# Where twenty modulation chunks are worked: from the differential attention to the GLA levels and the retention heads

### What is the reference?

```python
D_MODEL, SEQ, CTX_LEN, DEPTH = 1024, 256, 256, 2        # float32
for layer in range(DEPTH):
    need_ctx = layer < DEPTH - 1
    mod_l = cond_l @ w_mod[layer] + b_mod[layer]        # w_mod[layer]: (1024, 6144)
    mod_c = cond_c @ w_mod[layer] + b_mod[layer]
    sh1, sc1, gt1, sh2, sc2, gt2 = jnp.split(mod, 6, axis=-1)      # for latent and context
    hl = modulate(rms_norm(x, g_pre_mix[layer]), sh1_l, sc1_l)     # the same for the context
    m_l, m_c = token_mixers(hl, hc, ...)    # retention, gated linear attention (GLA), differential attention
    x = x + gt1_l * rms_norm(m_l, g_post_mix[layer])
    hl2 = modulate(rms_norm(x, g_pre_ffn[layer]), sh2_l, sc2_l)
    f = moe_ffn(tokens, ...)                # 64 experts, top 6, one shared expert
    x = x + gt2_l * rms_norm(f, g_post_ffn[layer])
return x                                    # the latent stream alone
```

### What does the change do?

All twenty chunks keep their order but stand elsewhere. Layer 0 works twelve: at levels 0, 1, 2, 4, 5, 6 and 7, at the cross step and after each retention head's scores (chunks 4 to 11 of layer 0, then 0 to 3 of layer 1). Layer 1 works its other eight: at levels 0, 3 and 6, at the cross step and at the four heads. In both layers the differential attention has none. The gains and the flat vectors are then made once a layer, in unit 1 of its differential attention. `mod_turned` of every chunk after the first four takes its PSUM bank from pool `l` (bank 6).

```diff
--- before.py
+++ after.py
@@ -296,7 +296,21 @@
                     self.eng.wait_ge(self.s, self.n)
 
         BOOT_MODS = [(0, i) for i in range(4)]
-        LATER_MODS = [(0, i) for i in range(4, 12)] + [(n, i) for n in range(1, DEPTH) for i in range(12)]
+        NV = len(LEVELS) + 1
+        PLACES = [("level", v) for v in range(NV)] + [("cross", 0)] + [("head", h) for h in range(4)]
+        WORK = [{}, {}]
+        WORK[0].update(zip([("level", v) for v in (0, 1, 2, 4, 5, 6, 7)] + PLACES[NV:],
+                           [(0, i) for i in range(4, 12)] + [(1, i) for i in range(4)]))
+        WORK[1].update(zip([("level", v) for v in (0, 3, 6)] + PLACES[NV:], [(1, i) for i in range(4, 12)]))
+        LATER_MODS = [WORK[n][p] for n in range(DEPTH) for p in PLACES if p in WORK[n]]
+
+        def work_at(l, kind, at):
+
+            return WORK[l].get((kind, at))
+
+        def work_ahead(l, kind, at):
+
+            return WORK[l].get(PLACES[PLACES.index((kind, at)) - 1]) if (kind, at) != PLACES[0] else None
 
         def turned_before(eng, n, i):
 
@@ -325,7 +339,7 @@
 
             return [("mod", n, i) for n, i in (BOOT_MODS if l == 0 else [])] + \
                 [("in", l, i) for i in range(len(IN_LOADS))] + \
-                [("mod", n, i) for n, i in (LATER_MODS if l == 0 else [])] + \
+                [("mod",) + WORK[l][p] for p in PLACES if p in WORK[l]] + \
                 [("out", l, 0), ("out", l, 1), ("sh", l, 0)]
 
         def placed(l):
@@ -400,10 +414,17 @@
                         last = mm(b[32 * g:32 * g + 32, :], cnd[:, k, :], w[:, k, :], start=(k < 4), stop=(k >= 4))
                     done(last, ("modp", n, i))
 
+                def mod_step(kind, at):
+
+                    if work_at(l, kind, at):
+                        mod_rows(l, *work_at(l, kind, at))
+                    if work_ahead(l, kind, at):
+                        mod_turned(*work_ahead(l, kind, at))
+
                 def mod_turned(n, i):
 
                     taken(pe, ("modp", n, i))
-                    b = bank_of(pe, ("modt", n, i), "l" if n == 0 and (n, i) not in BOOT_MODS else "g")
+                    b = bank_of(pe, ("modt", n, i), "g" if (n, i) in BOOT_MODS else "l")
                     r = slice(i % 2 * 64, i % 2 * 64 + 64)
                     for c in range(KO):
                         last = mm(b[r, 2 * c:2 * c + 2], modb(n, i)[:, c * 64:(c + 1) * 64], const("pick"), start=True, stop=True)
@@ -522,17 +543,13 @@
                     done(last, ("S", l, p))
                 NL = len(LEVELS) + 1
                 for v in range(NL):
-                    if l == 0:
-                        mod_rows(0, *LATER_MODS[v])
-                        if v:
-                            mod_turned(*LATER_MODS[v - 1])
+                    mod_step("level", v)
                     pe.wait_ge(sem(f"gla_qk{l}"), v + 1)
                     buf = QKb[v % 2]
                     gla_scores(v, lambda r, t: buf[r, 0, t * P:(t + 1) * P],
                                lambda r, t: buf[r, 1, t * P:(t + 1) * P], own if v < NL - 1 else other)
 
-                if l == 0:
-                    mod_turned(*LATER_MODS[NL - 1])
+                mod_step("cross", 0)
                 pe.wait_ge(sem(f"gla_qk{l}"), NL + 1)
                 buf = QKb[NL % 2]
                 bs = [bank_of(pe, ("gs", l, "x", h)) for h in range(4)]
@@ -592,6 +609,7 @@
                         n = SEQ if kt < 2 else ntok
                         done(mm(b[:, 0:n], qk[r, RK, kt * P:(kt + 1) * P], qk[r, RQ, 0:n], start=True, stop=True),
                              ("rs", l, h, kt))
+                    mod_step("head", h)
                 for t in range(TILES):
                     taken(pe, ("v", l, 0, t))
                     for h in range(4):
@@ -605,6 +623,7 @@
                             last = mm(b[half * 64:(half + 1) * 64, 0:w], vv[:, 0, kt, h * 64:(h + 1) * 64], ratt(h, kt)[:, 0:w],
                                       start=(n == 0), stop=(n == 3))
                     done(last, ("oT", l, 0, pr))
+                mod_turned(*work_at(l, "head", 3))
                 turned_back(0, "or")
 
 
@@ -660,10 +679,6 @@
                         last = tr(b[:, n * P:(n + 1) * P], tmp[:, (u % 2) * 1024:(u % 2) * 1024 + 512][:, n * P:(n + 1) * P], ident)
                     done(last, ("wt", l, u))
 
-                    if l + 1 < DEPTH and u < 12:
-                        mod_rows(l, l + 1, u)
-                    if l + 1 < DEPTH and 0 < u <= 12:
-                        mod_turned(l + 1, u - 1)
                     if h == 1 and t >= 2:
                         mix_T(t - 2)
                     if u:
@@ -1187,8 +1202,8 @@
                         decay(E[:, 6 * P:7 * P], 2, False, -1.0, BB[:, 2 * P:2 * P + 1])
                         last = decay(E[:, 7 * P:8 * P], 3, False, -1.0, st[:, 381:382])
                     last.then_inc(sem("gla_exp"), 1)
-                    if l == 0 and n:
-                        mod_copy(*LATER_MODS[n - 1])
+                    if n and work_at(l, "level", n - 1):
+                        mod_copy(*work_at(l, "level", n - 1))
                 def read_outT(i):
                     for pr in range(2):
                         key = ("oT", l, i, pr)
@@ -1213,6 +1228,8 @@
                     A(E4[:, 1, :], tmp[:, 512:1024], ACT.Exp, scale=lgb)
                     A(E4[:, 2, :], dist, ACT.Exp, scale=lgf, bias=c256f)
                     A(E4[:, 3, :], dist, ACT.Exp, scale=nlb, bias=c256b).then_inc(sem(f"ret_E{l}"), 1)
+                    mod_copy(*work_ahead(l, "head", h))
+                mod_copy(*work_at(l, "head", 3))
                 read_outT(0)
                 for t in range(nt):
                     copy(mix[:, t, 0:256], product(act, ("or", l, t))[:, 0:256], ("or", l, t))
@@ -1273,8 +1290,6 @@
                 for u, (t, h) in enumerate(units):
                     if u + 1 < len(units):
                         exps(u + 1)
-                    if l + 1 < DEPTH and 1 <= u <= 12:
-                        mod_copy(l + 1, u - 1)
                     nk = TOK if t < 2 else CTX
                     key = ("wt", l, u)
                     b = product(act, key)
@@ -1432,11 +1447,11 @@
                         taken(dve, ("modt", n, 2 * j + 1))
                         gain = vec[:, n, {SC1: 0, GT1: 1, SC2: 2, GT2: 3}[j], :].unsqueeze(2).to_broadcast([P, KO, 2])
                         last = STT(mods[:, n, j], mods[:, n, j], 1.0 if j in (SC1, SC2) else 0.0, gain, ALU.add, ALU.mult)
-                    last.then_inc(sem(f"{name}{n}"), 1)
+                    last.then_inc(sem(name), 1)
 
                 def vectors_flat(n):
 
-                    dve.wait_ge(sem(f"{'modded' if n else 'gained'}{n}"), 1)
+                    dve.wait_ge(sem("gained"), n + 1)
                     V.tensor_copy(modg[:, :].rearrange("p (j s k) -> p j s k", j=3, s=2),
                                   mods[:, n, GT1:SC2 + 1].rearrange("p j k s -> p j s k")).then_inc(sem("modg_ready"), 1)
 
@@ -1450,7 +1465,7 @@
                     mod_column(0, len(BOOT_MODS) - 1)
                     taken(dve, ("modt", 0, 0))
                     taken(dve, ("modt", 0, 1))
-                    mod_gains(0, (SC1,), "modded")
+                    mod_gains(0, (SC1,), "modded0")
                     normalised(0, 2)
                     normalised(0, 3)
                     boot(dve)
@@ -1533,14 +1548,10 @@
                                                       masks[:, v, :].unsqueeze(1).to_broadcast([P, nt, P]), data), key)
                         else:
                             release(V.tensor_copy(atto[:, h, 0:nt, :], data), key)
-                    if l == 0 and v:
-                        mod_column(*LATER_MODS[v - 1])
-                if l == 0:
-                    mod_column(*LATER_MODS[NL - 1])
-                    taken(dve, ("modt", 0, 2 * SH2))
-                    taken(dve, ("modt", 0, 2 * SH2 + 1))
-                    mod_gains(0, (GT1, SC2, GT2), "gained")
-                    vectors_flat(0)
+                    if work_ahead(l, "level", v):
+                        mod_column(*work_ahead(l, "level", v))
+                if work_ahead(l, "cross", 0):
+                    mod_column(*work_ahead(l, "cross", 0))
                 for h in range(4):
                     key = ("gs", l, "x", h)
                     b = product(dve, key)
@@ -1573,6 +1584,7 @@
                             at = 1024 + (kt - 2) * 512
                             ins = TT(ratt(h, kt)[:, 0:ntok], b[:, 0:ntok], tmp[:, at:at + ntok], ALU.mult)
                         release(ins, key)
+                    mod_column(*work_ahead(l, "head", h))
 
                 units = [(t, h) for t in range(nt) for h in range(4)]
 
@@ -1632,17 +1644,21 @@
                     p1 = tmp[:, (u % 2) * 1024 + 512:(u % 2) * 1024 + 512 + nk]
                     link(TS(p1, p1, st[:, o + 7:o + 8], None, ALU.mult))
```

(20 more changed lines are left out.)

### What did one profiled run look like?

The page is one execution under the profiler, slowest core; times in us unless marked ns, Lnnn a source line. Parts: engine busy times, 40 slices in busy tenths (PEclk is TensorE's granted clock), DMA queues, the critical chain, the costliest instruction groups (busy, mean ns, idle before and its releaser), DMA issues.

```text
span 2096.0 us, 22625 instructions
## 1 busy us (share of the span) xinstructions
PE 1700.7 (81%) x7898; PEld 816.9 (39%) x7898; DVE 510.7 (24%) x1144; ACT 449.9 (21%) x880; POOL 214.6 (10%) x366
## 2 busy tenths in 40 slices
PE   5999877889989888888786499768887777878783
PEld 2444453446633333333233265444632332323331
DVE  1001355547411110111001701365610100001014
ACT  2311234534111111111111411334211111111111
POOL 0000300000011111111111000200011111111110
PEclk8999878989999999999999699869998999989897
DMA  9212453845299899999987412103689999999963
GB/s 347 78 40 81 172 190 135 312 167 211 80 407 417 351 417 418 384 417 405 417 360 270 162 42 94 67 0 124 249 348 416 414 404 409 403 405 375 412 266 141
DMA packets 144217, 566.28 MB, mean 270 GB/s; under 512 B 25178, under 2 KB 25892, under 8 KB 108708
## 3 DMA queue, kind: packets, MB, share of 16 engines
q1 hardware_dynamic: 121684, 524.61, 63.4%
q0 software_dynamic: 22464, 40.94, 5.2%
q10 hardware_dynamic: 16, 0.00, 0.0%
HBM read 614.72 MB, written 41.99 MB: 313 GB/s over the span
## 4 chain that ended last, share of the span: by engine, by line
PE 52%; DMA 30%; DVE 8%; ACT 4%; issue 3%; SPq 3%; POOL 0%; DVEq 0%; POOLq 0%; ACTq 0%
DMA wreg<-in_w_exp_up 25%; PE bank L855 18%; PE bank L424 8%; PE bank L430 7%; PE bank L716 4%; PE bank L876 4%; DMA wreg<-in_w_mod 3%; SPq L1004 2%; PE bank L400 2%; DVE areg L1866 1%; PE bank L745 1%; PE bank L843 1%; DMA vreg<-in_w_mod 1%; PE bank L409 1%; PE bank L753 1%
## 5 line engine op out<-in xcount | busy, mean ns | idle before, releaser
L855 PE MATMUL bank<-wreg,hreg 128*64 128x512 f32 x1152 | 291.8, 664 | 92.1 <-DMA wreg<-in_w_exp_up 89.5
L855 PE MATMUL bank<-qkreg,hreg 128*64 128x512 f32 x576 | 269.8, 624 | 46.4 <-issue 46.4
L855 PE MATMUL bank<-vreg,hreg 128*64 128x512 f32 x576 | 270.4, 625 | 0.0
L855 PEld LDWEIGHTS bank<-wreg,hreg 128*64 128x64 f32 x1152 | 95.1, 153 | 285.6 <-issue 285.6
L1821 DVE TENSOR_TENSOR tmp<-tmp,bank 128x256 f32<-128x256 f32 x72 | 30.3, 421 | 696.2 <-ACT tmp L1353 696.2
L1353 ACT ACTIVATE tmp<-bank 128x256 f32<-128x256 f32 x72 | 27.7, 385 | 650.2 <-PE bank L855 650.2
L855 PEld LDWEIGHTS bank<-qkreg,hreg 128*64 128x64 f32 x576 | 80.6, 144 | 215.3 <-issue 214.1
L424 PE MATMUL bank<-hreg,wreg 128*128 128x512 f32 (+2 forms) x416 | 159.8, 543 | 0.0
L430 PE MATMUL bank<-wreg,hreg 128*128 128x512 f32 (+1 forms) x384 | 158.5, 573 | 0.8 <-ACT hreg L1094 0.8
L876 PE MATMUL bank<-wreg,tmp 128*64 128x512 f32 x576 | 131.5, 597 | 24.0 <-issue 22.7
L876 PE MATMUL bank<-qkreg,tmp 128*64 128x512 f32 x288 | 130.3, 595 | 24.3 <-issue 24.3
(11 more groups left out here) (271 smaller groups left out, 1786.5 us busy)
## 6 DMA issues: line engine op xcount, KB each, us to landing
wreg<-in_w_exp_gate SPq DMA_DIRECT2D x72, 1024.0 KB
wreg<-in_w_exp_up SPq DMA_DIRECT2D x72, 1024.0 KB
wreg<-in_w_exp_down SPq DMA_DIRECT2D x72, 1024.0 KB
wreg<-in_w_mod SPq DMA_DIRECT2D x22, 2048.0 KB, 9.8
qkreg<-in_w_exp_gate SPq DMA_DIRECT2D x36, 1024.0 KB
qkreg<-in_w_exp_up SPq DMA_DIRECT2D x36, 1024.0 KB
qkreg<-in_w_exp_down SPq DMA_DIRECT2D x36, 1024.0 KB
vreg<-in_w_exp_gate SPq DMA_DIRECT2D x36, 1024.0 KB
```

The source lines that it names most:

```text
L855: last = mm(bank[2 + h][i * SLOTS:(i + 1) * SLOTS, :].rearrange("p (a n) -> p a n", a=2), xT[:, k, i * SLOTS:(i + 1) * SLOTS], w[i][:, :, ...
```

### What were the times without the change?

| | |
|---|---|
| time, median of three runs | 2099.92 us (2085.35 to 2104.05) |
| the profiled execution's own time / its span | 2097.83 us / 2096.0 us |
| granted TensorE clock, mean | 0.907 of full speed |
| PE, DVE, ACT, POOL busy | 1700.7, 510.7, 449.9, 214.6 us |
| chain that ended last | PE 52%, DMA 30%, DVE 8%, ACT 4% |
| DMA wreg<-in_w_mod in that chain | 3% of the span |

### Faster or slower?

The kernel now needs 0.8% less time.

The changed kernel takes 2080.86 us (median of seven runs, 2071.99 to 2085.84) against 2098.87 us for the kernel before (seven runs, 2085.35 to 2104.05): a ratio of 0.992 with a 95% interval of 0.9899 to 0.994, about 18 us faster. Its profiled execution took 2077.62 us, with a span of 2075.8 us.

The account below looks back on a forecast made before the run. Modulation weight loads were taken to bound layer 0's differential attention. Terms of -31 - 2 + 3 + 12 = -18 us led from 2099.9 to about 2082 us, range 2065 to 2098 us.

Parts of the forecast that it names:

- -2 us in its levels: Layer 0's levels: load pace about kept, one chunk goes from level 3 to the cross step, counted as 2 us gained.
- +3 us at its heads: Layer 0's retention heads: the last chunk rows and turning stand partly on the path, 3 us lost.
- +12 us in layer 1: Layer 1 takes eight chunks: 9 us lost in the levels, which had none, and 3 us at the heads.
- the main term: Layer 0's differential attention without chunks: 100.5 us falls to 66 to 70 us, about 31 us off.
- The reason given for the main term: Layer 0's differential attention: modulation weight loads bound it, as two slots let only two loads run ahead; 8.33 us wait shown.
- four chunks there hide for the most part: Layer 0's retention heads, bound by ScalarE and VectorE in turn: four chunks mostly hide there, with 3 us lost.
- The way to the slower side: Late loads stall every engine: 12 us more at layer 0's heads, 20 in layer 1, about 2114 us; slower by over 1%: 0.08.

### Why was the prediction right?

The forecast was 2082 us, by -31 us in layer 0's differential attention, -2 us in its levels, +3 us at its heads and +12 us in layer 1; measured were 2080.86 us. The time and the size of the main term held. The reason given for the main term held only in part, and the sizes of two smaller terms missed in opposite directions: layer 0's heads lost 4.9 us more than forecast, layer 1 lost 3.2 us less. That the sum came within about 1 us is luck in part, the more so as single executions of the changed kernel differ by up to 14 us.

**The main cause.** Taking twelve modulation chunks out of layer 0's differential attention shortened that stage from 100.5 to 69.4 us, 31.1 us, and it outweighs the 7.9 us given back at layer 0's heads and 8.8 us in layer 1. A chunk is eight row matmuls and eight small matmuls that turn their result, with a copy on ScalarE and an addition on VectorE; with twelve of them gone TensorE's busy time fell by 31.4 us (80.16 to 48.78 us) and its idle time stayed (20.4 and 20.6 us). The size had been worked out from layer 1's stage, which has no chunk and takes 38.4 us for its eight units, plus 28 to 32 us for layer 0's eight shorter units and two more tiles: 66 to 70 us. That way of sizing needs no view on what held the stage before, which is why it held in spite of the next point. The shorter units and tiles took 31.0 us, inside the estimate; that the forecast of 31 us then matched to a tenth is luck, since the estimate allowed 30 to 34 us.

**The reason given for it was half right.** The prediction said that the loads of the modulation weights bound the stage. With these loads cut to an eighth in the kernel before, the stage still took 92.4 us. In several of its units TensorE alone was then on the chain: transposes, rows, turning, values and scores of a unit in 5.6 us, against a unit pace of 3.0 us without chunks. And in the kernel before itself TensorE had sat idle for loads only 6.6 us, while the chain showed waits of 8 to 12 us each. With the loads whole and about half of the chunks' matmuls away it took 93.9 us, and TensorE sat idle for loads 13.1 us. With both cut it took 81.5 us. So two limits of nearly the same length lay over one another, the load pace of two slots (10 to 14 us for a pair of chunks on the chain) and TensorE's program order (5.6 us a unit); the chain that ended last names whichever came last, and here it named the DMA. A change that had only sped up the loads would have won about 8 us, not 31 us. How the last 12.1 us, from 81.5 to 69.4 us, divide between the remaining matmuls (TensorE was busy 15.4 us more than in the changed kernel), ScalarE's copies, VectorE's additions and the lower clock stays open. The Trainium skill, page "PSUM — Partial Sum Buffer", section "Engine vs sequencer instructions", says that matmuls start and complete in program order. The trace agrees: in the kernel with fewer chunk matmuls and whole loads, TensorE sat idle for 2.83 us until a chunk's load had landed, and the value products behind that chunk, whose operand ScalarE had copied by 345.0 us, started only at 352.37 us, after the chunk's rows and turning.

**The heads of layer 0 cost more than forecast.** The step that was mis-sized is "four chunks there hide for the most part", put at 3 us. Measured are 7.9 us (19.7 to 27.6 us), of which the value products behind them gave 1.3 us back. It can be worked out afterwards: before, TensorE was busy 11.9 us of 19.7 us, so only 7.8 us could hide anything. The chunks' rows and turning take 15.2 us on the chain of the changed kernel (rows 1.85, 1.85, 3.57 and 3.55 us, turning 1.02, 1.02, 1.36 and 1.02 us). 15.2 - 7.8 = 7.4 us must show, and 7.9 us did. TensorE then is busy 27.58 us of 27.60 us. The 15.2 us depend on the clock: with the low-clock durations that the prediction used (3.64 and 1.80 us) the same sum would be 14 us, with the high-clock ones (1.85 and 1.02 us) 3.7 us. Late loads are ruled out: with all moved loads cut to an eighth the heads took 27.56 us.

**Layer 1 cost less than forecast.** Its levels took 6.2 us more (9 forecast) and cross step to heads 3.5 us more (3 forecast), less 0.9 us at the value products: 8.8 us instead of 12 us. One reason is in the granted clock: it rose from 0.64 to 0.74 in the levels with the chunks' matmuls in, and 128 score matmuls that had been there took 7.7 us instead of 9.9 us. TensorE's idle time does not account for these levels alone: 16.6 us of chunk matmuls came in where it had been idle 14.4 us, yet 6.2 us were lost, as it still waited 6.5 us for VectorE.

**Layer 0's levels** were forecast 2 us shorter: 1.7 us measured, and 2.5 us more at the cross step and GLA's value products, where the granted clock rose from 0.64 to 0.88 with the chunk's rows put in. Neither is sure: three other kernels that leave the levels as before took 59.8 to 60.7 us for them, against 60.5 us in the changed one, and with the same chunk at the cross step one kernel took 15.7 us there instead of 13.9 us. The loads still hold the levels in part, since with short loads they take 53.8 us instead of 60.5 us.

**The way to the slower side did not come.** It was that late loads would stall the heads and layer 1. With short loads the changed kernel's heads and layer 1's levels move by less than 1 us.

**Layer 0's part alone does not pay.** With it alone, and the other eight chunks left in its differential attention, that stage took 88.0 us and the kernel 2094.8 us against 2094.9 us before. It is the emptying of the stage that pays: these eight chunks cost 18.6 us there and 8.8 us in layer 1. Layer 1's part alone was not run.

### What carries over to other kernels?

Size such a move from a stage that already runs without the work, not from the wait that the chain names: two limits of similar length can lie over one another, and taking away the named one alone gives little. At the place where the work goes, what can hide is that stage's length less TensorE's busy time; add up the moved matmuls, at the clock that they will get, and take the rest as the least cost. At layer 0's heads this gave 7.4 us of 7.9 us, in layer 1's levels only 2.2 us of 6.2 us, where TensorE also waits for VectorE between its pieces. To see whether a load holds a stage, read how long TensorE sat idle for it, and not only the length of its row on the chain.

### What did the runs show of the hardware?

What was not expected is how far the granted TensorE clock can undo a cut in matmuls. At layer 0's heads half of the matmuls were left out (88 instead of 162), and the stretch shrank by 1.2 us only: the granted clock fell from 0.81 to 0.61, and the scores of one head took 5.41 us (the 1.2 GHz level) instead of 2.77 us (the 2.4 GHz level). At layer 1's heads the same cut gave 4.3 us of 25.7 us, with the clock down from 0.73 to 0.59. It works the other way too: the stretch behind the heads, retention's value products, ran at 1.00 instead of 0.82 after TensorE had been busy throughout, and took 7.3 us instead of 8.6 us (its 16 matmuls of 512 columns 597 ns each instead of 804 ns). With no chunk at the heads, three other kernels took 8.4 to 9.9 us there. In layer 0's differential attention the clock fell from 0.90 to 0.73 once the chunks were gone, and 31.1 us were still gained.

Retention's value products in layer 0, before and after the change:

```profile
327.90:336.46 8.56, 8.13 (x42) 3.77 (x42) 0.00 (x0) 1.81 (x5) 0.00 (x0) 0.82 0.00 0
328.60:335.90 7.30, 7.30 (x58) 4.64 (x58) 0.17 (x1) 1.89 (x6) 0.00 (x0) 1.00 0.83 289
```
